# Sample query groups, cache stores and tap fillers reordered in a two-layer attention and convolution step on eight cores

**Profile.** How to read it: one execution, slowest core, us unless ns; L and a number is a source line. 1 busy time by engine, 2 the same in 40 slices (tenths; PEclk the granted TensorE clock), 3 DMA queues, 4 the chain that set the end, 5 groups by cost and what they waited for, 6 DMA issues and landing times.

```text
span 1678.4 us, 32584 instructions; the slowest of 8 cores (1667.7 to 1678.4 us)
## 1 busy us (share of the span) xinstructions
PE 1499.2 (89%) x12145; PEld 745.2 (44%) x12268; DVE 698.9 (42%) x1257; ACT 780.2 (46%) x1281; POOL 317.3 (19%) x387
## 2 busy tenths in 40 slices
PE   0869986998989999999979999999798999999995
PEld 0424441333324545645545556465444444444443
DVE  0227655343444767420333565531051645422217
ACT  1456446545451557214427284723234455842256
POOL 1018641000000544100101142400000133100001
PEclk9979997999999999999989999999999999999998
DMA  9965740225826328834234343326224253554402
GB/s 177 227 198 111 120 76 1 51 51 97 130 51 154 72 55 138 148 68 77 37 67 74 57 73 67 62 49 101 53 52 76 53 101 57 134 113 75 76 1 101
DMA packets 23735, 146.03 MB, mean 87 GB/s; under 512 B 2464, under 2 KB 5024, under 8 KB 8096
## 3 DMA queue, kind: packets, MB, share of 16 engines
q0 software_dynamic: 16560, 118.89, 40.1%
q1 hardware_dynamic: 7024, 25.07, 4.4%
HBM read 250.25 MB, written 10.49 MB: 155 GB/s over the span
## 4 chain that ended last, share of the span: by engine, by line
PE 75%; ACT 8%; issue 6%; DVE 5%; DMA 4%; POOL 0%; ACTq 0%; DVEq 0%; POOLq 0%; SPq 0%
PE ps L664 31%; PE ps L674 21%; PE ps L698 7%; PE ps L720 4%; PE ps L601 2%; DMA RING<-W 2%; DMA vP<-ARENA 2%; PE ps L620 2%; PE ps L688 2%; ACT ARENA L764 2%; PE ps L645 2%; ACT ps L788 1%; PE ps L647 1%; ACT HP L832 1%; DVE ARENA L1056 1%
## 5 line engine op out<-in xcount | busy, mean ns | idle before, releaser
L664 PE MATMUL ps<-ARENA,RING 128*128 128x512 bf16 (+2 forms) x2334 | 470.6, 354 | 6.8 <-ACT ARENA L790 1.8
L664 PEld LDWEIGHTS ps<-ARENA,RING 128*128 128x128 bf16 x2368 | 229.3, 99 | 231.5 <-issue 23.7
L1068 POOL DMA_DIRECT2D RING<-W x111 | 61.7, 556 | 998.7 <-PE ps L664 384.4
L674 PE MATMUL ps<-HP,RING 128*128 128x512 bf16 x979 | 235.5, 386 | 8.3 <-issue 4.3
L674 PE MATMUL ps<-HS,RING 128*128 128x352 bf16 (+1 forms) x1269 | 235.6, 340 | 7.1 <-ACT ARENA L790 4.2
L788 ACT ACTIVATE ps<-ps,VEC 128x512 f32<-128x512 f32 (+1 forms) x224 | 134.5, 601 | 219.2 <-PE ps L674 217.2
L996 DVE SCALAR_TENSOR_TENSOR ARENA<-ps,COEF,ARENA 128x352 f32<-128x352 f32 (+2 forms) x208 | 128.4, 631 | 235.3 <-PE ps L664 235.2
L996 DVE SCALAR_TENSOR_TENSOR RP<-ps,COEF,RP 128x512 f32<-128x512 f32 x160 | 119.0, 749 | 165.9 <-PE ps L664 154.2
L674 PEld LDWEIGHTS ps<-HS,RING 128*128 128x128 bf16 x1280 | 123.2, 98 | 111.8 <-issue 13.1
L674 PEld LDWEIGHTS ps<-HP,RING 128*128 128x128 bf16 x1024 | 96.2, 99 | 128.5 <-issue 28.0
L764 ACT ACTIVATE ARENA<-ps 128x1024 bf16<-128x1024 f32 (+1 forms) x132 | 119.3, 904 | 66.8 <-PE ps L620 66.6
(11 more groups left out here) (106 smaller groups left out, 1613.1 us busy)
## 6 DMA issues: line engine op xcount, KB each, us to landing
RING<-W POOLq DMA_DIRECT2D x111, 1024.0 KB, 9.6
ARENA<-xT SPq DMA_DIRECT2D x3, 1408.0 KB, 26.2
ARENA<-xS SPq DMA_DIRECT2D x1, 4224.0 KB, 19.6
yP<-RP SPq DMA_DIRECT2D x8, 512.0 KB, 5.9
RP<-xP SPq DMA_DIRECT2D x1, 2048.0 KB, 17.2
RP<-xP POOLq DMA_DIRECT2D x1, 2048.0 KB, 46.5
ARENA<-xH SPq DMA_DIRECT2D x1, 2048.0 KB, 36.9
yS<-ARENA SPq DMA_DIRECT2D x4, 512.0 KB, 2.7
```

The costliest lines, as they stand in the source:

```text
L664: i = pe.matmul(ps[:, b, 0:tw], slot[:, kc, m % 4 * 128:(m % 4 + 1) * 128], src[:, kc, c0:c0 + tw], start=kc == 0, stop=kc == 7)
L674: i = pe.matmul(ps[:, b, 0:tw], slot[:, kc, m % 4 * 128:(m % 4 + 1) * 128], H[s][:, kc, a0:a0 + tw], start=kc == 0, stop=kc == 7)
```

**Old kernel.**

| | before |
|---|---|
| time, median of 3 runs | 1683.79 us (1683.43 to 1685.91) |
| profiled execution: its own time, span of the slowest core | 1680.29 us, 1678.4 us |
| TensorE (PE) busy | 1499.2 us, 89% of the span |
| VectorE (DVE), ScalarE (ACT), GpSimd (POOL) busy | 698.9, 780.2, 317.3 us |
| chain that ended last, by engine | PE 75%, ACT 8%, issue 6%, DVE 5%, DMA 4% |
| weight load `RING<-W` | 111 of 1024 KB, median 9.6 us to landing |
| stores `kP`, `vP` | 32.1 and 33.5 us from issue to landing |
| load of `ROPE` | 6.8 us from issue to landing |

**Task.**

```python
for i in range(2):
    sh1, sc1, g1, sh2, sc2, g2 = split(silu(cond) @ ada_w[i] + ada_b[i])   # per group
    h = x * (1 + sc1) + sh1
    if i == 0:
        q, k, v = split(h @ w_qkv)             # prompt k, v are outputs too
        # prompt: softmax attention over 256 tokens, with a sink logit
        # sample: axial rope on q and k; window of +-128 tokens and 256 cached keys
        sub = attention(q, k, v, sink) @ w_o
    else:
        a, gate = split(h @ pw1_w + pw1_b)
        u = depthwise_conv31(a * sigmoid(gate)) + dw_b
        sub = silu(layer_norm(u)) @ pw2_w + pw2_b
    x = layer_norm(ALPHA * x + g1 * sub)
    h = x * (1 + sc2) + sh2
    sub = square(relu(h @ w1 + b1)) @ w2 + b2
    x = layer_norm(ALPHA * x + g2 * sub)
```

**Patch.** The diff does four things. `KOUT` and `VOUT` move into the ring slots of the pieces `ada0_2a` and `ada0_2b`, whose loads are held until step `("rk", 1, 1)` and the end of the two stores; the stores go from SyncE's queue to GpSimd's, and `ROPE` is loaded right after the inputs. Section B begins with the sample's own k groups, then the halo's. Eight of the 24 `rq` groups leave section B for the places of the eight `idle` steps in C, alternating with the first eight `hid` groups, with temporary tiles of their own; the `ada` groups in B stand 2.5 main steps apart where they stood 4 apart. In the convolution two matmul groups are put before the first tap part of each half and two behind each group of taps.

```diff
@@ conv_part
         main.append(("sec", "T"))
+        other(2)
         for g in range(2):
-            for part in range(5):
+            for part in range(len(TAP_PARTS)):
                 main.append(("tap", s, o, g, part))
                 other(gap)
+            other(2)
@@ schedule
-    main = [("rk", "halo", m) for m in range(2)] + [("v", 1, b) for b in (0, 1, 10, 11)]
-    main += [("rk", t, m) for t in range(3) for m in range(2)] + [("rq", t, m) for h in range(2) for t in range(3) for m in range(4 * h, 4 * h + 4)]
-    adas = [(2 + 4 * i, ("ada", 0, 2 + i // 2, i % 2)) for i in range(8)]
-    o += [("sec", "B")] + merge(main, attn(0, 1, 1.05), adas)
+    main = [("rk", t, m) for t in range(3) for m in range(2)]
+    main += [("rk", "halo", m) for m in range(2)] + [("v", 1, b) for b in (0, 1, 10, 11)]
+    main += [("rq", t, m) for t in range(3) for m in range(4)] + [("rq", 0, m) for m in range(4, 8)]
+    adas = [(7 + 2.5 * i, ("ada", 0, 2 + i // 2, i % 2)) for i in range(8)]
+    o += [("sec", "B")] + merge(main, attn(0, 1, 0.95), adas)
...
-    main = linear(0, "wo") + [("v", 1, b) for b in range(2, 10)] + b0[0][:8] + [("idle",)] * 8 + b0[0][8:] + b0[1] + b0[2]
+    main = linear(0, "wo") + [("v", 1, b) for b in range(2, 10)] 
+    main += [x for i in range(8) for x in (b0[0][i], ("rq", 1 + i // 4, 4 + i % 4))] + b0[0][8:] + b0[1] + b0[2]
@@ place_pieces
+HOLD = {"ada0_2a": ('rk', 1, 1), "ada0_2b": ('rk', 1, 1)}
...
+        if p in HOLD:
+            n = max(n, steps.index(HOLD[p]))
@@ build_program
+          [view(X0 + 64000, [352], F32), view(X0 + 54336, [352], F32)]]     # RT[2]
...
-    KOUT, VOUT = view(X0 + 49152, [2, 1024], F32), view(X0 + 57344, [8, 256], F32)
+    KOUT = RING[SLOT["ada0_2a"]].rearrange("p c n -> p (c n)").bitcast(F32).rearrange("p (m n) -> p m n", m=2)
+    VOUT = RING[SLOT["ada0_2b"]].rearrange("p c n -> p (c n)").bitcast(F32).rearrange("p (b n) -> p b n", b=8)
...
+    LATE = ROPES[-8:]
+    ROPE_BUF = {x: 0 if x[1] == "halo" else n % 2 if x not in LATE else 1 + n % 2 for n, x in enumerate(ROPES)}
@@ pe_program, sc of the sample
-                    q.wait_ge(rope_set, ("rq", 2, 7))
+                    q.wait_ge(rope_set, ("rq", 2, 4 * jp + 3))
@@ dve_program, ao
+                if s == 1:
+                    q.wait_ge(rope_mm, ("rq", min((qcol + nqw - 1) // 352, 2), 7))
@@ pool_program, load
+                if p in HOLD:
+                    q.wait_ge(k_out, "k")
+                    q.wait_ge(v_out, "v")
                 pool.dma_start(out=RING[SLOT[p]], in_=W[PIDX[p.split(".")[0]]]).then_inc(*w_in[SLOT[p]].on(p, 16))
@@ pool_program, preph
                 pool.dma_start(out=VC, in_=vctx_d).then_inc(*vc_in.on("vc", 16))
+                q.wait_ge(k_copy, ("k", 0, 1, 1))
+                pool.dma_start(out=kPo, in_=KOUT).then_inc(*k_out.on("k", 16))
+                q.wait_ge(v_copy, ("v", 0, 7))
+                pool.dma_start(out=vPo, in_=VOUT).then_inc(*v_out.on("v", 16))
@@ sp_program
         sp.dma_start(out=XH, in_=xH).then_inc(*xh_in.on("x", 16))
-        q.wait_ge(k_copy, ("k", 0, 1, 1))
-        sp.dma_start(out=kPo, in_=KOUT).then_inc(*k_out.on("k", 16))
-        q.wait_ge(v_copy, ("v", 0, 7))
-        sp.dma_start(out=vPo, in_=VOUT).then_inc(*v_out.on("v", 16))
-        q.wait_ge(k_out, "k")
-        q.wait_ge(v_out, "v")
         sp.dma_start(out=ROPE, in_=rope_d).then_inc(*rope_in.on("rope", 16))
```

More of the change, by code:

```diff
@@ L406, in build_program @@
     DEN = view(X0 + 8192, [2, 512], F32)
-    RT = [[view(X0 + 12288 + i * 2048, [512], F32) for i in range(2)], [view(31232, [352], F32), view(X0 + 61440, [352], F32)]]
+    RT = [[view(X0 + 12288 + i * 2048, [512], F32) for i in range(2)], [view(31232, [352], F32), view(X0 + 61440, [352], F32)],
+          [view(X0 + 64000, [352], F32), view(X0 + 54336, [352], F32)]]
     HT = [view(X0 + 12288 + i * 2048, [512], F32) for i in range(3)]
@@ L464, in build_program @@
     ROPES = [x for x in STEPS if x[0] in ("rk", "rq")]
-    ROPE_BUF = {x: 0 if x[1] == "halo" else n % 2 for n, x in enumerate(ROPES)}
-    ROPE_PREV = {x: next((y for y in reversed(ROPES[:n]) if ROPE_BUF[y] == ROPE_BUF[x]), None) for n, x in enumerate(ROPES)}
+    LATE = ROPES[-8:]
+    ROPE_BUF = {x: 0 if x[1] == "halo" else n % 2 if x not in LATE else 1 + n % 2 for n, x in enumerate(ROPES)}
+    ROPE_PREV = {x: next((y for y in reversed(ROPES[:n]) if ROPE_BUF[y] == ROPE_BUF[x]), ("rk", "halo", 1) if ROPE_BUF[x] == 2 else None) for n, x in enumerate(ROPES)}
     made = {}
@@ L761, in act_program @@
                 q.wait_ge(sc_mm, step)
+                if no == 0:
+                    q.wait_ge(prep_h, ("halo", 7))
                 if no >= PT_SLOTS:
@@ L784, in act_program @@
                     else:
-                        q.wait_ge(rope_set, ROPES[-1])
+                        q.wait_ge(rope_set, ROPES[-9])
                     act.activation(HT[no % 3][:, 0:tw], ps[:, b, 0:tw], AF.Relu, bias=vcol(f"b1_{l}", f * 8 + m)).then_inc(*relu_set.on(step))
@@ L868, in dve_program @@
                     q.wait_ge(mods_set, ADAS[ADAS.index(step) - 1])
-                if (l, j, h) == (0, 2, 0):
-                    q.wait_ge(v_out, "v")
                 dve.transpose(ADAT.rearrange("p m k -> p (m k)"), ps[:, banks.of(step), 0:128]).then_inc(*ada_turned.on(step))
```

**Outcome.** New time over old: 0.9863, so faster.

The changed kernel takes 1663.11 us (median of 4 runs) where the kernel before took 1684.01 us beside it: ratio 0.9863, 95% interval 0.9838 to 0.9888. In one of the 4 runs (1684.48 us) the cores 4 to 7 had a granted clock of 0.95 to 0.97 where the others had 0.98; medians of runs keep such slow runs, the ratios are of the runs without them. The medians differ by 20.9 us, and the ratio stands for 23. The profiled execution took 1662.39 us, its slowest core 1660.6 us. "issue" in such a view is idle time for which the profile shows nothing that the engine waited for.

A forecast was written before the change was run, and what follows sets the result against it. The prediction took TensorE to bound the kernel nearly everywhere (89% busy). Gains of 6 + 8 + 7 = 21 us, all on TensorE's path, took 1683.8 to 1663 us, with 1651 to 1675 in 8 cases of 10.

The forecast's parts named there:

- Waits ahead of taps, "about half covered: 7 us": Convolution: tap groups wait 5.9, 4.5 and 3.0 us for banks and inputs; fillers cover about half, gaining 7 us.
- the charge of one half: Convolution: fillers, taken from work done later anyway, were to cover only about half the tap groups' waits: 7 us.
- Early rope table and halo, less the late loads: 6 us: Section B: 8.4 us of rope waits and most of the halo's 2.9 go; 5 us of new waits leave about 6.
- the 5 us that were charged: Section B: new waits because held ada pieces are issued some ten microseconds before use and take 9.6 us to land.
- Eight query groups moved to section C: 8 us: Sections B and C: 11 us leave B, C has 16 us free; 2 to 3 us charged, about 8 gained.
- 11 us leave section B: Section B: moving eight query groups of 1.37 us each was to take 11 us out of it.
- The step on section C: Section C: 16 of 42 us are free and the clock should recover; partly covered waits and rope cost 2 to 3.
- The strongest way to the other side, late loads at each of four pairs: Section B: late ada loads stop TensorE some 6 us per pair, C grows 11 us, about 1690 us; slower: chance 0.04.

**Why the total came out as predicted, from terms that did not.**

The forecast was 1663 us, the sum of three gains of 6, 8 and 7 us; the kernel took 1663.1 us. The main cause of the 20.9 us (1684.0 to 1663.1 us) is the matmul groups put around the convolution taps. Alone, added to the kernel before, they brought 12.8 us (ratio to the kernel before 0.9924, 0.9904 to 0.9945); with them taken out of the changed kernel, the time from the sample's output projection to the end was 1128.6 us, as before the change (1128.9), where the changed kernel takes 1115.1. The other 8 us were won before the sample's output projection, which starts at 537.3 us where it started at 545.2.

- *Waits ahead of taps, "about half covered: 7 us".* Right in kind, mis-sized. All 13.4 us of waits that the trace named ahead of taps went to zero, and the stretch behind the sample's projection shrank by 10 to 14 us (in the runs that had all fillers). Some 2 us of waits turned up ahead of other groups: all named waits of TensorE in that stretch fell from 38.0 to 26.7 us (medians of the cores). With the groups ahead of each half's first tap part left out, 8.2 us of waits came back and the stretch grew by 4 to 8 us. The step that failed is the charge of one half: the fillers were work that TensorE has to do anyway, and two groups (2.6 us of sample work, 3.6 us of prompt work) are about as long as the longest wait, 3.0 us, and longer than all others. The Trainium skill, "Perfetto Trace Analysis", section "Matmuls", wants independent matmul groups to rotate through PSUM banks so that emptying one overlaps the next group's matmuls; the trace agrees: the four tap banks are refilled at once in the kernel before (5.9 us of waits for VectorE), and with groups in other banks between them that wait is 0. Whether the clock added to the gain is not shown: in the two stretches with taps its mean grant on core 2 was 0.97 and 0.95 before and 0.99 and 1.00 after, but the gain is about as large as the waits alone.
- *Early rope table and halo, less the late loads: 6 us.* Right in kind, too small. With all 24 query groups still in section B, the changed kernel's prompt output projection starts at 184.1 us (197.1 before): 13 us, of which 11 are left at the sample's projection (534.3 against 545.2). The step that failed is the sum of that section's waits. The rope waits of 5.20 and 3.21 us and the halo's 2.9 us are gone; in their place TensorE waits 4 to 7 us for the first late weight load, about the 5 us that were charged. What the forecast left out is the last attention output, for which TensorE waited 4.0 us before the projection in the kernel before and which, in that run, query groups cover. The early table, the new order and the denser attention were not run apart, so how the 13 us divide is read from waits and not shown.
- *Eight query groups moved to section C: 8 us.* Wrong: the move is worth nothing measurable. With the groups put back in section B the kernel took 0.987 of the time of the kernel before (0.984 to 0.990); with them moved it took 0.9863 and 0.9881 in two sets of runs. The step that failed is that 11 us leave section B: with the groups gone, the prompt's projection started only 0.7 us earlier (183.4 against 184.1; 182.5 in the second set). Eight groups fewer leave the attention without matmuls beside it at the end: 4.0 us of waits on ScalarE's exponentials and 4.8 us on the last attention output, which the groups had filled. The step on section C was near: from the prompt's to the sample's output projection the moved groups add 3.6 us (353.9 against 350.3 us), where 2 to 3 were charged, and the granted clock rose there as forecast (0.92 against 0.83 on core 2). That the bare end costs time was tested: with the attention packed to end before the remaining groups, the prompt's projection starts at 175.2 us and the kernel takes 1655.3 us where the changed kernel took 1664.4 beside it. Not all of this is the bare end: the wait for the last attention output fell from 4.8 to 1.3 us, but the wait for the first late weight load fell too, from 4.3 to 1.8 us (core 2).
- *The strongest way to the other side, late loads at each of four pairs.* The forecast gave a small chance to loads of `ada` weights that stop TensorE by some 6 us at each of four pairs. Only the first load came late by much, 4.3 to 7.1 us by core; all later ones together cost 2.9 us at most.

The terms were 6, 8 and 7 us; measured, they are about 11 (at the sample's projection, with the groups still in section B), nothing or a loss of up to 3, and 10 to 14. That the sum was met is luck: the errors cancelled.

**What to carry to other kernels.**

A wait that the trace names ahead of a bank's refill or of a stage's first use is worth close to its length if independent work as long as the wait can be put there: here 13.4 us of waits gave 10 to 14 us. Work that is moved out of a section need not shorten it: here 11 us of matmuls left and the section became 0.7 us shorter, as the attention that ran beside them then ended bare. Look at what runs beside the work, and let the side chain end before the main work does.

**What the runs showed of the hardware.**

Transfers landed sooner when fewer ran beside them. With two weight loads of 1 MB held back on GpSimd's queue and the stores out of SyncE's, the sample's inputs on SyncE's queue landed in 15.0 us instead of 26.2 (`xT`) and 24.3 instead of 36.9 (`xH`); no run parts the two reasons. The stores `kP` and `vP`, moved to GpSimd's queue, landed in 6.9 and 9.2 us instead of 32.1 and 33.5, but they were also issued 16 and 15 us later (at 83.7 and 84.2 us instead of 67.8 and 69.1), when the inputs had landed (DMA view of the changed kernel, 60 to 130 us):

```profile
ARENA<-rope SPq DMA_DIRECT2D x1, 1536.0 KB, 26.8
kP<-RING POOLq DMA_DIRECT2D x1, 1024.0 KB, 6.9
vP<-RING POOLq DMA_DIRECT2D x1, 1024.0 KB, 9.2
```

The rope table now takes 26.8 us from its issue, right behind the inputs on the same queue, and still no wait for it is left in section B. The Trainium skill, "Trainium Kernel Development and Optimization", section "Key Constraints", says that the queues of SyncE, ScalarE and GpSimd share the same 16 DMA engines and interleave; these landing times fit that.
